# Inverse deviation of three LayerNorms: square root and reciprocal in place of logarithm and exponential

**Trace summary.** The page is one execution under the profiler, slowest core; times in us unless marked ns, Lnnn a source line. Parts: engine busy times, 40 slices in busy tenths (PEclk is TensorE's granted clock), DMA queues, the critical chain, the costliest instruction groups (busy, mean ns, idle before and its releaser), DMA issues. The chain is left out here.

```text
span 1809.7 us, 25323 instructions
## 1 busy us (share of the span) xinstructions
PE 1715.1 (95%) x10068; PEld 1439.4 (80%) x10068; DVE 996.0 (55%) x1614; ACT 746.2 (41%) x1151; POOL 872.0 (48%) x499
## 2 busy tenths in 40 slices
PE   4999999999899999999999997999978999999997
PEld 2888767755487889999999995777766878889886
DVE  2134345666567866464646668750287885343354
ACT  2531323655434853232323336442435583333344
POOL 1342212166536366464644654343335757566475
PEclk9999999999999999999999998999989999999999
DMA  9312242255412121212121234322201323333231
GB/s 350 87 48 58 59 140 94 99 179 173 132 47 70 47 70 59 82 59 82 56 74 59 70 109 145 105 58 60 69 1 42 99 70 116 95 94 112 76 117 58
DMA packets 189515, 163.81 MB, mean 91 GB/s; under 512 B 17742, under 2 KB 168494, under 8 KB 189398
## 3 DMA queue, kind: packets, MB, share of 16 engines
q1 hardware_dynamic: 187616, 160.92, 29.1%
q10 hardware_dynamic: 1782, 1.28, 0.2%
HBM read 160.08 MB, written 2.10 MB: 90 GB/s over the span
## 5 line engine op out<-in xcount | busy, mean ns | idle before, releaser
L3182 POOL TENSOR_TENSOR wsplit<-wsplit_raw,wsplit 128x512 fp32r<-128x512 f32 x108 | 149.9, 1408 | 118.3 <-DVE wsplit_raw L2724 105.5
L2565 DVE SCALAR_TENSOR_TENSOR xT<-ps,modc,xT 128x512 f32<-128x512 f32 (+1 forms) x168 | 104.1, 656 | 149.8 <-PE ps L1016 127.9
L1016 PE MATMUL ps<-us_a,wsplit 128*128 128x512 f32 x864 | 179.8, 355 | 3.1 <-DVE us_a L2825 1.7
L3167 POOL TENSOR_TENSOR wsplit<-ring,wsplit 128x1024 fp32r<-128x1024 f32 (+1 forms) x48 | 112.4, 2354 | 112.3 <-ACT wsplit L1900 112.3
L1016 PEld LDWEIGHTS ps<-us_a,wsplit 128*128 128x128 f32 x864 | 142.2, 188 | 27.7 <-DVE us_a L2825 2.4
L1016 PE MATMUL ps<-h,wsplit 128*128 128x512 f32 x720 | 156.0, 376 | 1.0 <-DVE hu L2648 1.0
L1016 PE MATMUL ps<-us_b,wsplit 128*128 128x512 f32 x720 | 151.1, 354 | 1.7 <-DVE us_b L2825 1.7
L1912 ACT ACTIVATE wsplit<-wsplit_raw 128x512 fp32r<-128x512 f32 x108 | 68.4, 633 | 203.9 <-DVE wsplit_raw L2724 203.9
L1016 PEld LDWEIGHTS ps<-h,wsplit 128*128 128x128 f32 x720 | 127.8, 188 | 26.1 <-DVE hu L2648 1.2
L3182 POOL TENSOR_TENSOR wsplit<-ring,wsplit 128x512 fp32r<-128x512 f32 x81 | 115.4, 1436 | 61.0 <-ACT wsplit L1912 61.0
L1016 PEld LDWEIGHTS ps<-us_b,wsplit 128*128 128x128 f32 x720 | 118.4, 188 | 21.5 <-DVE us_b L2825 2.1
(11 more groups left out here) (482 smaller groups left out, 3969.8 us busy)
## 6 DMA issues: line engine op xcount, KB each, us to landing
ring<-in_ffn_w_in SPq DMA_DIRECT2D x88, 512.0 KB, 3.8
ring<-in_mod_w SPq DMA_DIRECT2D x77, 512.0 KB, 4.5
ring<-in_ffn_w_out SPq DMA_DIRECT2D x40, 512.0 KB, 3.4
ring<-in_m_w_in SPq DMA_DIRECT2D x24, 512.0 KB, 3.7
ring<-in_ab_w_in SPq DMA_DIRECT2D x21, 512.0 KB, 3.9
mod_rest<-in_mod_w SPq DMA_DIRECT2D x10, 512.0 KB, 15.7
ring<-in_ab_w_out SPq DMA_DIRECT2D x8, 512.0 KB, 4.4
ring<-in_m_w_out SPq DMA_DIRECT2D x8, 512.0 KB, 4.0
```

The source lines that it names most:

```text
L1016: mm = pe.matmul(dst[:, a:b], w, h[:, a:b], start=st, stop=sp_)
L2565: ins = dve.scalar_tensor_tensor(xT[:, m, a:b], pair[:, a:b], modc[:, l, g, m, v:v + 1], xT[:, m, a:b], ALU.mult, ALU.add)
L3167: pool.tensor_tensor(down_unit(l, g, q, 1), down_ring(l, g, q), down_unit(l, g, q, 0).bitcast(F32), ALU.subtract).then_inc(lo_made, 1)
L3182: pool.tensor_tensor(w_op(l, p, o, 1), src, w_op(l, p, o, 0).bitcast(F32), ALU.subtract).then_inc(s_lo, 1)
```

**Timings so far.**

- median of 3 runs: 1808.71 us (1808.62 to 1814.11)
- profiled execution, its time: 1811.48 us
- profiled execution, its span: 1809.7 us
- TensorE matmul busy: 1715.1 us (95%)
- VectorE busy: 996.0 us (55%)
- ScalarE busy: 746.2 us (41%)
- GpSimd busy: 872.0 us (48%)
- mean granted TensorE clock: 0.983 of full speed

**Computes.**

```python
def _layer_norm(x, g, b):
    xf = x.astype(jnp.float32)
    mu = jnp.mean(xf, axis=-1, keepdims=True)
    var = jnp.mean(jnp.square(xf - mu), axis=-1, keepdims=True)
    return ((xf - mu) * lax.rsqrt(var + EPS) * g + b).astype(x.dtype)
...
x = _layer_norm(ALPHA * x + ml[2] * y_lat, ln_g[l, 0], ln_b[l, 0])
x = _layer_norm(ALPHA * x + ml[5] * _swiglu(_modulate(x, ml[3], ml[4]), ffn_w_in[l], ffn_w_out[l]),
                ln_g[l, 1], ln_b[l, 1])
```

**Patch.** The table that ScalarE loads ahead of the norm is that of the square root. After the variance there is one ScalarE instruction in place of two (logarithm, then exponential with scale -0.5, each with its own table). VectorE takes the reciprocal in place, after its first centring and before the other two; the semaphore of the inverse deviation counts two steps a norm.

```diff
         def layer_norm(i):
             l, nt = i // 2, NT[i // 2]
-            act.activation(late_c[:, 0, 0, 0:1], epsc[:, :], ACT.Ln)
+            act.activation(late_c[:, 0, 0, 0:1], epsc[:, :], ACT.Sqrt)
...
             act.wait_ge(ln_var, i + 1)
-            step(act.activation(lnr[:, 0:nt], s2[:, 0:nt], ACT.Ln))
-            act.activation(lnr[:, 0:nt], lnr[:, 0:nt], ACT.Exp, scale=-0.5).then_inc(ln_rstd, 1)
+            act.activation(lnr[:, 0:nt], s2[:, 0:nt], ACT.Sqrt).then_inc(ln_rstd, 1)
...
-            for k in range(LEAD):
+            centre(0)
+            dve.wait_ge(ln_rstd, 2 * i + 1)
+            dve.reciprocal(lnr[:, 0:nt], lnr[:, 0:nt]).then_inc(ln_rstd, 1)
+            for k in range(1, LEAD):
                 centre(k)
-            dve.wait_ge(ln_rstd, i + 1)
+            dve.wait_ge(ln_rstd, 2 * i + 2)
...
-                    dve.wait_ge(ln_rstd, 4)
+                    dve.wait_ge(ln_rstd, 7)
```

**Estimate beforehand.** TensorE, busy 95% of the span, was taken as the bound, so the change counts only where it waits for a LayerNorm. First, second and third norm +1, +3.5 and +2.7 us: sum +7 us, 1816 us, range 1811 to 1821.

**Outcome.** The kernel now needs 0.73% more time.

The changed kernel takes 1823.14 us (median of 9 runs, 1821.44 to 1830.87) against 1809.46 us for the kernel before (median of 9, 1807.89 to 1816.26): slower, ratio 1.0073, 95% interval 1.006 to 1.0086. The profiled execution took 1824.09 us (span 1822.4 us); that of before 1811.48 us (span 1809.7 us).

The account below looks back on a forecast made before the run.

Parts of the forecast that it names:

- The reciprocal costs 4.8 us for 768 columns and 3.3 us for 512: On VectorE at each norm: about 6 ns a column, estimated from one-column (159 ns) and eight-column (202 ns) reciprocals.
- What ScalarE saves is worth nothing, and no table load comes back elsewhere: At each norm ScalarE drops one table load and one Exp, about 2.1 us, releasing almost nothing; Copies and Identity need no load.
- The second norm loses 3.5 us: At the second norm: +3.5 us, part of the reciprocal hidden while VectorE's three subtractions are stretched to 5.99 us beside GpSimd.
- The third norm loses 2.7 us: At the third norm, where TensorE idles 1.02 us for VectorE to free a bank: nearly all the reciprocal counts, +2.7 us.
- The first norm has some 4 us of slack, so that only 1 us is lost: At the first norm: VectorE leads TensorE by some 4 us, TensorE has late tiles to work on, so +1 us.
- The strongest rival: VectorE's wide reciprocal streams one column a cycle, 0.95 us, mostly paid by the earlier square root: 1809 us; within 0.3% had 0.27.

**Why the prediction came out right in direction and too small in size.**

The forecast was a loss of 7 us, 1816 us, at most 1821 us; the changed kernel takes 1823.14 us against 1809.46 us, 13.7 us more (ratio 1.0073). The main cause is the length of VectorE's reciprocal, 4.94 us for 768 columns and 3.34 us for 512, which stands ahead of the multiplications that normalise. With a reciprocal that nobody reads put into the kernel before, the time was 1824.37 us beside 1808.49 us; with the changed kernel's square root kept and the reciprocal taken out, it was 1809.16 us beside 1810.48 us for the kernel before.

- *The reciprocal costs 4.8 us for 768 columns and 3.3 us for 512.* Right. It was worked out from reciprocals of one and eight columns (159 and 202 ns); measured were 4.94 and 3.34 us, 6.2 ns a column against 946 ns / 768 = 1.2 ns for the multiplication, about five times. The Trainium skill, in "VectorE: DVE Perf Modes", section "First, the fixed hardware budget", says that the reciprocal is an iterated divide with a repeat count of eight. It gives no time for it; this trace shows the factor of five.
- *What ScalarE saves is worth nothing, and no table load comes back elsewhere.* Right. The kernel with the square root alone stands at 0.9994 (0.9983 to 1.0006): VectorE's own centrings ended the wait in it, as before. ScalarE's table loads fell from 32 to 29, one a norm.
- *The second norm loses 3.5 us, because the reciprocal runs through a stretch in which the centrings would stand beside GpSimd.* Right: TensorE's wait grew from 5.67 to 8.80 us. With all centrings ahead of the reciprocal, so that nothing is hidden, the wait was 10.7 us.
- *The third norm loses 2.7 us.* The mechanism was right, the size too small: its stage (from one norm's squaring of the mean to the next norm's, here to the end) grew by 4.40 us, its wait from 1.02 to 5.32 us. The first multiplication came 3.20 us later, counted from that squaring (8.28 against 5.08 us). The other 1.1 us of the wait arose on the way to TensorE: two of VectorE's operations were stretched to 2.9 us beside GpSimd's splits, where before one had stood 2.89 us and one 1.81 us. That part does not come with every reciprocal: with the one that nobody reads, put into the kernel before, the two took 2.86 and 1.80 us, the wait was 4.20 us and the stage grew by 3.30 us.
- *The first norm has some 4 us of slack, so that only 1 us is lost.* This is the step that failed. The slack was 1.18 us: in the kernel before, VectorE's multiplication frees the bank that TensorE's next products are written to at 605.23 us, and TensorE begins them at 606.41 us. The prediction does not say where its 4 us come from. They fit a timeline of the kernel before that begins at 610 us; there the first line of these products, below, shows the first matmul that overlaps the stretch and not the first of the group, and 609.83 - 605.23 is 4.6 us.

```profile
609.83 30.67 PE L1016 MATMUL ps<-h,wsplit 128*128 128x256 f32 x173
```

The reciprocal made the first norm's first multiplication 4.80 us later; two operations stretched to 3.16 us, in place of one of 3.15 and one of 1.81 us, added about 1.4 us. These 6.2 us less the slack are 5.0 us; the wait measured 4.88 us. Around it TensorE's granted clock fell (0.91 from 600 to 640 us against 1.00 before), and the 192 products behind it took 36.12 us against 34.08. At their end the changed kernel lay 7.1 us behind, at the end of the stage 6.17 us. With the change at this norm alone the kernel took 1817.01 us beside 1808.49 us (1.0049, 1.0034 to 1.0064), so it is the costliest of the three.

The sum forecast was 1 + 3.5 + 2.7 = 7.2 us; the stages gave 6.17 + 3.33 + 4.40 = 13.9 us. Of the 6.7 us that were missing, 5.2 are the first norm's, 1.7 the third's, and the second's 0.2 go the other way. The right slack alone would have made the first term 4.8 - 1.2 = 3.6 us; the stretched operations (about 1.4 us) and the lower clock (2.0 us), which the prediction did not have, make up the rest, less what the stage gained back. The strongest rival, a reciprocal that streams like the multiplication in 0.95 us, is refuted by the 4.94 us.

**What to carry to other kernels.**

Moving work off an engine pays only where that engine is last; here ScalarE's saving lay behind three centrings of VectorE, and the replacement went onto the engine that was last. Price a wide operation by the slope of its narrow forms in the same trace, not by another operation of the same width: that gave 4.8 us where 4.94 was measured. And read slack from the first instruction of a group on the waiting engine, in a stretch that begins well ahead of it: an engine without a wait may be only 1.18 us from one.

**What the runs showed of the hardware that was not expected.**

- At the second norm of the changed kernel the reciprocal ran from 1113.53 us on, beside GpSimd's centring (1110.62 to 1115.29), and took the same 4.94 us as at the first norm, where GpSimd's had ended before it. A one-input minimum on the same 768 columns in its place took 0.55 us at the first norm and 3.93 us beside GpSimd at the second; it ended at 1114.82 us, 0.42 us after GpSimd's last operation of that stretch. The Trainium skill, "SBUF — State Buffer", section "SBUF: two separate sides", says that VectorE, in a two-port mode or with two SBUF inputs, and GpSimd take a shared pair of ports as an exclusive lock, and the one that comes second fully blocks. The 3.93 us agree with that if the minimum ran in such a mode, which no run here shows; the reciprocal showed no such block.
- A wait of 4.88 us on TensorE (605.38 to 610.26 us, at the first norm of the changed kernel) cost more than itself: the granted clock fell from the higher of its two levels (2.4 GHz) to the lower (1.2 GHz). It was 0.91 of full speed from 605 to 610 us, 0.51 from 610 to 616 us and 1.00 again from 616 to 640 us. In the four profiles with a wait of 4.88 to 5.05 us in this place, the 192 matmuls behind it took 35.46 to 36.92 us; in the three without, 34.08 us each. The windows of the changed kernel and of before, in this order (from:to, length, busy us of TensorE, its weight loads, VectorE, ScalarE and GpSimd, granted clock, DMA share, GB/s):

```profile
600.00:640.00 40.00, 35.12 (x188) 30.32 (x187) 33.64 (x38) 32.97 (x53) 6.89 (x4) 0.91 0.16 51
```

```profile
600.00:640.00 40.00, 40.00 (x229) 34.73 (x228) 33.63 (x33) 34.44 (x52) 11.70 (x6) 1.00 0.20 63
```

- The part ahead of the first norm, with the same instructions in every kernel, took 578.43 to 583.66 us in these profiles. In the three longest of them the granted clock from 400 to 500 us was 0.95, in the changed kernel and the one of before 0.98. Such 2 to 3 us lie in a stretch that the change does not touch, and a difference of that size between single profiles is best read stage by stage.
